# Per-token factors along the columns: TensorE transposes of a broadcast column in place of float32 products with the identity

**Profile.** How to read it: one execution, slowest core, us unless ns; L and a number is a source line. 1 busy time by engine, 2 the same in 40 slices (tenths; PEclk the granted TensorE clock), 3 DMA queues, 4 the chain that set the end, 5 groups by cost and what they waited for, 6 DMA issues and landing times.

```text
span 2306.6 us, 36956 instructions
## 1 busy us (share of the span) xinstructions
PE 2282.9 (99%) x15474; PEld 2038.1 (88%) x15474; DVE 1336.7 (58%) x2558; ACT 1065.5 (46%) x2064; POOL 235.6 (10%) x248
## 2 busy tenths in 40 slices
PE   8999999999999999999999999999999999999998
PEld 7888878999978998889999999999989888979887
DVE  6544433467754223456455676547667876677875
ACT  5533322354542223354443555445466554466553
POOL 0000000322201012100002221120100110100110
PEclk9999999999999999999999999999999999999999
DMA  7422224211224222233333222535524555323544
GB/s 304 169 75 74 74 110 183 93 63 67 74 96 146 88 74 77 97 131 107 110 128 130 108 78 107 177 142 215 163 92 146 183 174 187 131 92 131 193 172 144
DMA packets 52630, 294.50 MB, mean 128 GB/s; under 512 B 9009, under 2 KB 15409, under 8 KB 21169
## 3 DMA queue, kind: packets, MB, share of 16 engines
q1 hardware_dynamic: 52464, 292.15, 35.5%
HBM read 288.98 MB, written 3.41 MB: 127 GB/s over the span
## 4 chain that ended last, share of the span: by engine, by line
PE 93%; DVE 4%; ACT 2%; DMA 0%; issue 0%; SPq 0%; DVEq 0%; ACTq 0%
PE PS L580 91%; PE PS L584 2%; DVE TM L2337 1%; ACT TMG L1623 1%; ACT TM L1623 0%; DVE wl L2356 0%; DVE colS L2345 0%; DMA raw<-in_wpk 0%; DVE colS L2889 0%; DVE TMG L2345 0%; DVE wl L2358 0%; DVE HY L2345 0%; ACT HY L1623 0%; DVE colC L2345 0%; DVE colC L2728 0%
## 5 line engine op out<-in xcount | busy, mean ns | idle before, releaser
L580 PE MATMUL PS<-HY,wh 128*128 128x512 f32 (+3 forms) x4944 | 1280.3, 342 | 3.3 <-DVE HY L2345 1.0
L580 PEld LDWEIGHTS PS<-HY,wh 128*128 128x128 f32 (+2 forms) x4944 | 848.5, 189 | 117.2 <-issue 3.9
L580 PE MATMUL PS<-HY,wl 128*128 128x256 f32 (+1 forms) x3000 | 926.5, 309 | 0.0
L2356 DVE TENSOR_TENSOR wl<-raw,wh 128x1280 fp32r<-128x1280 f32 (+3 forms) x241 | 350.5, 1454 | 430.4 <-ACT wh L1633 430.2
L580 PEld LDWEIGHTS PS<-HY,wl 128*128 128x128 f32 x3000 | 567.4, 189 | 30.0
L580 PE MATMUL PS<-wh,HY 128*128 128x256 f32 x2916 | 551.7, 286 | 0.2
L580 PEld LDWEIGHTS PS<-wh,HY 128*128 128x128 f32 x2916 | 461.9, 191 | 3.4 <-ACT TM L1623 1.6
L1623 ACT ACTIVATE TM<-PS 128x512 f32<-128x512 f32 (+5 forms) x383 | 189.8, 509 | 588.6 <-PE PS L580 477.8
L580 PE MATMUL PS<-wl,HY 128*128 128x256 f32 x1458 | 412.5, 283 | 0.0
L1633 ACT ACTIVATE wh<-raw 128x1280 fp32r<-128x1280 f32 (+2 forms) x247 | 296.9, 1202 | 217.9 <-PE PS L580 146.3
L580 PEld LDWEIGHTS PS<-wl,HY 128*128 128x128 f32 x1458 | 279.4, 192 | 0.4
(11 more groups left out here) (192 smaller groups left out, 1698.4 us busy)
## 6 DMA issues: line engine op xcount, KB each, us to landing
raw<-in_wpk SPq DMA_DIRECT2D x233, 1024.0 KB, 4.8
raw<-in_wpk SPq DMA_DIRECT2D x32, 704.0 KB, 4.1
TM<-in_wpk SPq DMA_DIRECT2D x6, 1024.0 KB, 16.5
X<-in_xin SPq DMA_DIRECT2D x1, 2048.0 KB, 14.9
Y<-in_wpk SPq DMA_DIRECT2D x2, 1024.0 KB, 20.4
Y<-bias_d SPq DMA_DIRECT2D x4, 512.0 KB, 11.0
raw<-in_wpk SPq DMA_DIRECT2D x3, 512.0 KB, 3.9
T<-in_tabs SPq DMA_DIRECT2D x1, 1216.0 KB, 5.5
```

Of the source, the lines that this page charges most:

```text
L580: return P.x.matmul(o, l, r, start=start, stop=stop)
L2356: D.x.tensor_tensor(wl[:, s, 0:c], raw[:, r, 0:c], wh[:, s, 0:c], ALU.subtract).then_inc(*lo_split.mark((u, 0)))
```

**Starting point.**

| what | value |
|---|---|
| median of 3 runs | 2309.08 us (2305.63 to 2309.43) |
| span of the profiled execution | 2306.6 us |
| TensorE matmuls (PE) busy | 2282.9 us, 99% |
| weight loads (PEld) busy | 2038.1 us, 88% |
| VectorE (DVE) busy | 1336.7 us, 58% |
| ScalarE (ACT) busy | 1065.5 us, 46% |
| GpSimd (POOL) busy | 235.6 us, 10% |
| chain that ended last | PE 93%, DVE 4%, ACT 2% |
| mean granted TensorE clock | 0.999 |

**Computes.**

```python
def rms_norm(x, g):
    xf = x.astype(jnp.float32)
    y = xf * lax.rsqrt(jnp.mean(xf * xf, axis=-1, keepdims=True) + EPS)
    return (y * g.astype(jnp.float32)).astype(x.dtype)

def one_block(q_blk):              # dense attention; the others mask, add a bias or a sink
    s = jnp.einsum('bqhgd,bkhd->bhgqk', q_blk, k, preferred_element_type=jnp.float32) * scale
    p = jax.nn.softmax(s, axis=-1).astype(v.dtype)
    return jnp.einsum('bhgqk,bkhd->bqhgd', p, v)
...
for i in range(DEPTH):             # second block: 16 heads of self-attention, 4 of cross-attention
    x = x + (mixer_ab if i % 2 == 0 else mixer_cd)(...)
    x = x + memory_cross_attention(...)
    x = x + swiglu(...)
```

**Modification.**

`spread` with one column a token (g == 1) now issues TensorE transposes of the broadcast column. In the cross-attentions the same holds for each head. In the self-attentions the reciprocal is written to a tile of 128 columns, 64 alike for each head of the pair, and one transpose for each half of the queries serves both heads. The products of `spread` with two columns stay.

```diff
--- before.py
+++ after.py
@@ -551,6 +551,8 @@
         def head_rc(h, qt):
             return colS[:, 8 * (h % 4) + 6 + qt:8 * (h % 4) + 7 + qt]
 
+        pair_rc = [tm(4608 + 256 * i, [2, 128]) for i in range(2)]
+
         ident_r, window_r = HY[:, 0, 2048:2176], HY[:, 0, 2176:2432].rearrange("p (q k) -> p q k", q=2)
         window = winm.rearrange("p q k -> p (q k)")[:, 128:384]
         nsink = small[:, 40:48]
@@ -641,6 +643,9 @@
                 m = 128 // g
                 for i in range(n // 128):
                     c = y[:, at_ + g * i:at_ + g * i + g]
+                    if g == 1:
+                        t = turned(bank(b)[:, 128 * i:128 * i + 128], c.to_broadcast([128, 128]))
+                        continue
                     for q in range(g):
                         t = mm(bank(b)[m * q:m * q + m, 128 * i:128 * i + 128], c[:, q:q + 1].to_broadcast([128, m]), ident)
                 t.then_inc(*pe_step.mark(*events))
@@ -1239,13 +1244,15 @@
                     for h in (2 * p, 2 * p + 1):
                         P.wait_ge(dve_step, (stage, "rc", h))
                         ofree(h)
+                    if stage[0] == "x":
+                        for h in (2 * p, 2 * p + 1):
+                            for qt in range(2):
+                                t = turned(y_bank(stage, h)[:, 256 + 128 * qt:384 + 128 * qt], head_rc(h, qt).to_broadcast([128, 128]))
+                            t.then_inc(*pe_step.mark((stage, "den", h)))
+                        return
                     for qt in range(2):
-                        for h in (2 * p, 2 * p + 1):
-                            m = ofun(h).shape[0]
-                            o = 0 if m == 128 else 64 * (h % 2)
-                            t = mm(y_bank(stage, h)[o:o + m, 256 + 128 * qt:384 + 128 * qt], head_rc(h, qt).to_broadcast([128, m]), ident)
-                            if qt:
-                                t.then_inc(*pe_step.mark((stage, "den", h)))
+                        t = turned(y_bank(stage, 2 * p)[:, 256 + 128 * qt:384 + 128 * qt], pair_rc[p % 2][:, qt])
+                    t.then_inc(*pe_step.mark((stage, "den", 2 * p), (stage, "den", 2 * p + 1)))
 
                 def values(p):
                     for h in (2 * p, 2 * p + 1):
@@ -2910,7 +2917,11 @@
                         D.wait_own(dve_step)
                     if h >= 4:
                         D.wait_ge(pe_step, (stage, "den", h - 4))
-                    D.x.reciprocal(rc, sm_).then_inc(*dve_step.mark((stage, "rc", h)))
+                    if stage[0] == "x":
+                        D.x.reciprocal(rc, sm_).then_inc(*dve_step.mark((stage, "rc", h)))
+                    else:
+                        rc = pair_rc[h // 2 % 2][:, :, 64 * (h % 2):64 * (h % 2) + 64]
+                        D.x.reciprocal(rc, sm_.unsqueeze(2).to_broadcast([128, 2, 64])).then_inc(*dve_step.mark((stage, "rc", h)))
 
                 def normed_out(i):
                     h = last_head(stage, i)
```

**Estimate beforehand.** TensorE was taken to bound the kernel everywhere; about 1 us of gain in the self-attentions stood against wider reciprocals, mostly hidden, showing some tenths of a microsecond. Forecast: 2309 us, no change, range 2304.5 to 2313 us.

**After the run.** The edit hardly moved the run time (+0.48%).

The changed kernel takes 2319.65 us (median of 4 runs, 2317.33 to 2321.59) against 2309.26 us before: ratio 1.0048, 95% interval 1.0036 to 1.0059. It is slower by half a per cent, outside the range that was given.

A forecast was written before the change was run, and what follows sets the result against it.

The forecast's parts named there:

- I estimate 0.3 us for each of the wide ones: Self-attentions: a reciprocal growing from 2 to 128 elements a partition takes 0.3 us, some 0.3 us more per pair.
- that TensorE bounds the kernel where the change acts: Whole kernel: TensorE, busy for 99% of the span, is the limit, so the change is worth its saved issue time.
- that VectorE's idle time hides most of the growth: Self-attentions: most of the longer reciprocals is hidden; some tenths of a microsecond show at each stage's head and end.
- The strongest way to slower: Scores to exponentials: VectorE's extra 0.3 us shows for all 16 pairs, 2314 us; slower by over 0.2% given 0.11.
- That a float32 transpose costs what a float32 product costs: TensorE, 128 wide: 0.23 us for a transpose against 0.225 us for a product, so swapping them moves nothing visible.
- the 18 that were counted: Normalization spreads: 18 products become transposes, with no effect that can be seen.
- That the cross-attention would not move: Cross-attentions: swapping 16 products for transposes of like cost moves nothing that can be seen.

**Why the prediction was wrong.**

The forecast was no change, 2309 us with 2313 us as the upper end, and a slowdown of over 0.2% was given a chance of 0.11. The kernel became 10.4 us slower, by 0.45%, and the cause is one term, the wide reciprocal of the self-attentions: **a reciprocal that writes each result 64 times over pays for each of the 64, where a copy of the same shape is cheap**. With that alone added to the kernel before, and no transpose new, it took 2322.82 us, 14.0 us more than before; with the reciprocal back on 2 elements and a copy to spread it, and all else of the change kept, it took 2305.19 us, 14.5 us less than the changed kernel.

- *The step that failed: "I estimate 0.3 us for each of the wide ones".* This is the price of the reciprocal written to 128 elements a partition in place of 2. It was taken from a multiplication of 256 elements that takes 0.40 us, another operation than a division. The wide reciprocal takes 0.946 us, six times the narrow one's 0.158 and four times a copy to the same tile (0.226). Per further element that is (946 - 158) / 126 = 6.3 ns. The Trainium skill, "VectorE: DVE Perf Modes", section "First, the fixed hardware budget", says that reciprocal is an iterative division, with a repeat count of 8; this trace agrees in kind, by the fourfold time beside the copy.
- *The second step that failed: that TensorE bounds the kernel where the change acts, and that VectorE's idle time hides most of the growth.* In the first self-attention TensorE was indeed the limit: from one pair's reciprocals to the next it was busy throughout, and VectorE for 3.21 of 4.10 us in the pair shown. But the 1.54 us that a pair's two reciprocals grew by are more than the 0.9 us left: VectorE turned into the limit, at 4.92 us a pair, and the stage lost 6.3 us (before, then after; us, busy us of PE, PEld, DVE, ACT and POOL with instructions, granted clock, DMA share, GB/s):

```profile
1685.72:1689.82 4.10, 4.10 (x38) 2.96 (x38) 3.21 (x13) 3.86 (x15) 0.00 (x0) 1.00 0.12 52
```

```profile
1688.91:1693.83 4.92, 4.17 (x30) 2.83 (x30) 4.70 (x13) 3.81 (x14) 0.00 (x0) 1.00 0.00 0
```

In the second self-attention VectorE was the limit already for the later pairs: its narrow reciprocals came every 3.83 us with no idle time between, in the kernel before. There nearly all of the added time shows, 5.32 us a pair, and the stage lost 8.7 us. A share of 99% over the whole span said nothing of these stages.

- *The strongest way to slower was named rightly, the full extra time of VectorE on the path, but priced at 0.3 us a pair and so at 2314 us.* With 1.54 us a pair over 16 pairs it would have been 24.6 us more; 14 to 15 us of it shows.
- *That a float32 transpose costs what a float32 product costs was a misreading.* It took eight records of either for four operations, and what is said of the records beside the profile before, that a transpose leaves two, is wrong. A product leaves two, a transpose one. The counts in the changed kernel show it: its 42 transposes of columns (26 in the norms, 16 in the cross-attentions) leave 42 records, the 20 products that stay leave 40:

```profile
L586 PE MATMUL PS<-T,colS x42: 270/272/323, 29.6 to 2309.1; 128*128 128x128 f32 x42
```

```profile
L582 PE MATMUL PS<-T,colS x40: 272/273/323, 1623.7 to 1650.1; 128*64 128x128 f32 x40
```

From start to start a 128-wide product takes 0.225 us and a transpose 0.11 to 0.12 us. So the transposes save TensorE time: 0.15 us a pair in the self-attentions, and about 0.1 us each in the norms, of which there are 26 and not the 18 that were counted.

- *That the cross-attention would not move was right, though for another reason, and so by luck:* in the second one, where it was read, the denominators took half the time, and ScalarE's copies still ended the wait behind them, so nothing came of it.
- *A gain that was not foreseen.* Transposes in the norms and cross-attentions alone made the kernel 6.65 us faster (2302.17 us). The 26 new transposes in the norms explain at most 2.6 us of that, at 0.1 us each; most of the rest lies in products that the change does not touch, the gate and up products told at the end. The changed kernel's profile has 6.55 us of gain outside the self-attentions against 14.95 us of loss in them, and some 4.6 of the 6.55 us lie in those products. The kernel with the copy has as much of this unexplained gain, so its 3.6 us below the kernel before are not shown to be the transposes' own. The two comparisons on which the cause rests, the wide reciprocal alone with the kernel before and the copy with the changed kernel, are between kernels that agree in these products.

TensorE's granted clock fell in the changed kernel as well. In the second self-attention it was 0.50 (the lower of its two levels, 1.2 GHz) for about 7 us and later for about 3 us, each time around a TensorE wait, of 2.67 and 2.87 us. In the first spell VectorE stayed busy, here for 3.86 of 4 us (columns as above):

```profile
2038.00:2042.00 4.00, 3.91 (x17) 2.48 (x18) 3.86 (x8) 2.47 (x9) 0.00 (x0) 0.50 0.46 193
```

So there TensorE's half speed was hidden behind VectorE and is not the cause of the loss. With the wide reciprocal and no new transpose the pairs kept the same pace, and the clock over the stage was 0.91, against 0.87 in the changed kernel. The second spell lies in the tail, from the reciprocals of the last pair but one to the output projection. That tail, in the kernel before, with the wide reciprocal alone, in the changed kernel, and with the narrow reciprocal and a copy:

```profile
2042.69:2048.91 6.22, 4.92 (x47) 3.18 (x44) 2.18 (x10) 4.42 (x13) 0.00 (x0) 1.00 0.00 0
```

```profile
2056.30:2062.87 6.57, 4.87 (x48) 3.43 (x46) 5.17 (x10) 4.48 (x13) 0.00 (x0) 1.00 0.00 0
```

```profile
2051.85:2059.89 8.04, 5.30 (x28) 3.37 (x28) 5.17 (x10) 4.59 (x13) 0.00 (x0) 0.79 0.00 0
```

```profile
2039.70:2047.47 7.77, 6.49 (x33) 4.00 (x32) 3.13 (x14) 4.52 (x13) 0.00 (x0) 0.63 0.00 0
```

The two at a clock of 1.00 take 6.2 and 6.6 us, the two below it 8.0 and 7.8. A pair's values, 1.02 us from start to start at full clock, take 1.81 and 1.90 us in the latter two. So about 1.5 us of the changed kernel's loss go with the lower clock, and as much of what the second self-attention still loses with the copy; both come on top of VectorE's slower pace. Whether the transposes, which shorten TensorE's work, have a part in where the clock falls is not shown: it fell with the wide reciprocal alone and with the transposes and the copy (0.90 over the stage).

**What to carry to other kernels.**

Divide first and broadcast afterwards: the reciprocal here paid for every element that it wrote, so its result is taken once and copied (0.158 + 0.226 us, against 0.946). Before work is moved from TensorE to another engine, read that engine's idle time in the very stage, by its timeline and not by the shares over the span; an engine whose operations stand end to end there has no room, and even the copy lengthened its pairs. And price an operation by a row of the same operation, and count records per operation before durations are compared.

**What was not expected of the hardware.**

- A reciprocal of 128 float32 elements a partition takes 0.946 us on VectorE, a copy of as many 0.226 us, and a multiplication of 256 0.40 us.
- Each MATMUL record of a product with float32 columns and of a transpose lasts 272 to 273 ns at the median, but the product has two of them and the transpose one; by starts, they cost 0.225 us and 0.11 to 0.12 us. The Trainium skill, "TensorE: Matmul & The Clock Gate", "Part 4: PE-mode transpose", gives about 275 ns for a 128x128 bf16 transpose within a kernel: the records of the float32 transposes here are as long, but as the price of one among many that is over twice what their starts show.
- The gate and up products of the feed-forward, which no kernel here changes, follow one another every 352 ns or every 346 ns. In the first feed-forward the three kernels with transposes in the norms have the shorter interval (289 in 100 us), the kernel before and the one with the wide reciprocal alone the longer (284). In the second, the kernel with transposes in the norms and cross-attentions alone has the longer one again. It is worth 2 to 3 us in each feed-forward: from the first to the last of these products in the first one it is 187.4 us before, 185.2 in the changed kernel and 184.5 with the transposes in norms and cross-attentions alone. TensorE waits for nothing there in any of them, and what decides between the two stays open.
